# Layer kernel on 8 cores: tiles 5 to 8 take the first block of the first feed-forward layer inside pass 0

## What was changed

Pass 0 now takes block 0 (pieces 0 to 5) for the tiles 0 to 4 and for the tiles 5 to 8 of pass 1 as well: pieces 0 to 3 for the first tiles, then the same for the others, then 4 and 5 in turns. Both sets of down products of block 0 follow behind the first piece of block 1. Pass 1 has the blocks 1 to 3 only, 16 pieces. The pieces are numbered anew by their loads. The rows of tiles 5 to 8 are loaded by sync's queue early in pass 0 and normed there; their hidden values lie in the memory of the scores (`HID2` in `SC`). WIN and WOUT are loaded in turns, each every 12.4 units, from early in pass 0; WOUT had been loaded in pass 1. The table `gu0` changes: block 0 is stored in pass 0, most other pieces in pass 1, four in pass 3.

```diff
@@ -29,6 +29,33 @@
 NPASS = len(PASSES)
 
 
+def reused(s, b):
+
+    return s == 1 and b == 0
+
+
+GU_LOADS = [(s, c) for s in range(NPASS) for b in range(4) for c in BLOCKS[b] if not reused(s, b)]
+WD_LOADS = [(s, b) for s in range(NPASS) for b in range(4) if not reused(s, b)]
+
+
+def gu_number(s, c):
+    return GU_LOADS.index((0, c) if reused(s, 0) and c in BLOCKS[0] else (s, c))
+
+
+def wd_number(s, b):
+    return WD_LOADS.index((0, b) if reused(s, b) else (s, b))
+
+
+def last_up(n):
+    s, c = GU_LOADS[n]
+    return ("up", 1, c, 0) if s == 0 and c in BLOCKS[0] else ("up", s, c, len(pass_groups(s)) - 1)
+
+
+def last_down(n):
+    s, b = WD_LOADS[n]
+    return ("down", 1, 0, pass_tiles(1)[-1], 1) if (s, b) == (0, 0) else ("down", s, b, pass_tiles(s)[-1], 1)
+
+
 def first_tiles(g):
 
     return list(range(0, 5)) if g == 0 else list(range(4 * g + 1, min(NT, 4 * g + 5)))
...
@@ -64,14 +91,14 @@
 
 
 AT = {
-    "gu0": (1, 1, 0, 1, 0, 0, 1, 1, 0, 0, 1, 1, 3, 1, 1, 1, 0, 1, 1, 3, 1, 1),
+    "gu0": (0, 0, 0, 0, 0, 0, 1, 1, 3, 1, 1, 1, 3, 1, 1, 3, 1, 1, 3, 1, 1, 1),
     "gu1": (5, 4, 4, 2, 3, 3, 5, 3, 3, 3, 2, 3, 5, 3, 3, 4, 5, 3, 3, 4, 4, 4),
     "wd0": (0, 1, 1, 3),
     "wd1": (1, 3, 5, 4),
-    "win": (55.59, 7.41),
-    "wout": (0.41, 2.84),
-    "tables": 84.93,
-    "pool": 94.01,
+    "win": (5.6, 12.4),
+    "wout": (11.8, 12.4),
+    "tables": 104.93,
+    "pool": 112.01,
     "gfin": 27.35,
     "through": (3.8, 10.79),
     "start0": 1.26,
...
@@ -141,15 +168,28 @@
 def units(s):
 
 
+    def chunk(ps, c):
+        return [(kind, ps, c, gi) for gi in range(len(pass_groups(ps))) for kind in ("gate", "up")]
+
+    def downs(ps, b):
+        return [("down", ps, b, t, nh) for t in pass_tiles(ps) for nh in range(2)]
+
     out = []
     for b, chunks in enumerate(BLOCKS):
+        if s == 0 and b == 0:
+            for ps, c in ((0, 0), (0, 1), (0, 2), (0, 3), (1, 0), (1, 1), (1, 2), (1, 3), (0, 4), (1, 4), (0, 5), (1, 5)):
+                out += chunk(ps, c)
+            continue
+        if reused(s, b):
+            continue
         for ci, c in enumerate(chunks):
-            for gi in range(len(pass_groups(s))):
-                out.append(("gate", s, c, gi))
-                out.append(("up", s, c, gi))
-            if ci == 0 and (b > 0 or s > 0):
-                ps, pb = (s, b - 1) if b > 0 else (s - 1, 3)
-                out += [("down", ps, pb, t, nh) for t in pass_tiles(ps) for nh in range(2)]
+            out += chunk(s, c)
+            if ci == 0 and (s, b) == (0, 1):
+                out += downs(0, 0) + downs(1, 0)
+            elif ci == 0 and (s, b) == (1, 1):
+                out += downs(0, 3)
+            elif ci == 0:
+                out += downs(s, b - 1) if b > 0 else downs(s - 1, 3)
     if s == NPASS - 1:
         out += [("down", s, 3, t, nh) for t in pass_tiles(s) for nh in range(2)]
     return out
...
@@ -240,16 +280,17 @@
         fills = units(s)
         places = []
         for x, u in enumerate(fills):
-            if u[0] == "up" and u[3] == len(pass_groups(s)) - 1:
-                places.append((x + 0.1, ("load_gu", s * NCH + u[2] + 4)))
-                for kept_s, kept_c in [divmod(s * NCH + u[2] + 2, NCH)]:
-                    if kept_s < NPASS and gu_keep(kept_s, kept_c):
-                        places.append((x + 0.2, ("keep_gu", kept_s * NCH + kept_c)))
+            if u[0] == "up" and u == last_up(gu_number(u[1], u[2])):
+                n = gu_number(u[1], u[2])
+                places.append((x + 0.1, ("load_gu", n + 4)))
+                if n + 2 < len(GU_LOADS) and gu_keep(*GU_LOADS[n + 2]):
+                    places.append((x + 0.2, ("keep_gu", n + 2)))
                 for kept_b in range(4):
-                    if u[2] == BLOCKS[kept_b][3] and wd_keep(s, kept_b):
-                        places.append((x + 0.3, ("keep_wd", s * 4 + kept_b)))
-            if u[0] == "down" and u[3] == pass_tiles(u[1])[-1] and u[4] == 1:
-                places += [(x + 0.1 + 2.1 * part, ("load_wd", u[1] * 4 + u[2] + 1, part)) for part in range(3)]
+                    if u[2] == BLOCKS[kept_b][3] and (s, kept_b) in WD_LOADS and wd_keep(s, kept_b):
+                        places.append((x + 0.3, ("keep_wd", wd_number(s, kept_b))))
+            if u[0] == "down" and u == last_down(wd_number(u[1], u[2])):
+                n = wd_number(u[1], u[2])
+                places += [(x + 0.1 + 2.1 * part, ("load_wd", n + 1, part)) for part in range(3)]
             if u[0] == "down" and u[2] == 3 and u[4] == 1 and PASSES[u[1]][0] == 1:
                 t = u[3]
                 places += [(x + 0.5, ("sq", t, 3)), (x + 1.0, ("rstd", t, 3)), (x + 3.1, ("final", t)),
...
@@ -258,10 +299,15 @@
                     places.append((x + 12, ("load_h", t + HS)))
         if s == 0:
             places += [(0.5, ("flip", 3, 0)), (1.5, ("flip", 4, 0))]
-            places += [(7.2, ("load_wd", 0, 0)), (8.2, ("load_wd", 0, 1)), (9.2, ("load_wd", 0, 2)), (AT["tables"], ("load_const", 3)), (AT["pool"], ("load_const", 1))]
+            for i, t in enumerate(pass_tiles(1)):
+                places += norm_steps(t, 0, 6.4 + 1.9 * i)
+            places += [(2.1 + 3 * n, ("keep_gu", n)) for n in range(2) if gu_keep(*GU_LOADS[n])]
+            places += [(5.2, ("load_h", t)) for t in pass_tiles(1)]
+            places += [(9.3, ("load_wd", 0, 0)), (14.3, ("load_wd", 0, 1)), (19.3, ("load_wd", 0, 2)), (AT["tables"], ("load_const", 3)), (AT["pool"], ("load_const", 1))]
             places += [(AT["win"][0] + AT["win"][1] * i, ("load_win", i)) for i in range(8)]
+            places += [(AT["wout"][0] + AT["wout"][1] * i, ("load_wout", i)) for i in range(8)]
         if s == 1:
-            places += [(2.5, ("scale_pool",)), (AT["gfin"], ("load_const", 4))] + [(AT["wout"][0] + AT["wout"][1] * i, ("load_wout", i)) for i in range(8)]
+            places += [(2.5, ("scale_pool",)), (AT["gfin"], ("load_const", 4))]
         through = [j for j, item in enumerate(THROUGH) if item[0] == s]
         for i, j in enumerate(through):
             x = AT["through"][0] + (len(fills) - AT["through"][1]) * i / len(through)
...
@@ -285,18 +331,13 @@
                 k = max(i for i in range(len(room)) if room[i] <= w)
                 places.append((k + (w - room[k]) / (room[k + 1] - room[k]) - 0.001, st))
 
-        nxt = s + 1 if s == 0 else s + 1 if layer == 1 and s + 1 < NPASS else None
+        nxt = s + 1 if layer == 1 and s + 1 < NPASS else None
         if nxt is not None and PASSES[nxt][0] == 0:
             new = pass_tiles(nxt)
-            first = 40.0 if s == 0 else 6.0
-            room = len(fills) - 8.0 - first
             sets = [x for x, u in enumerate(fills) if u[0] == "down" and fills[x - 1][0] != "down"]
             for i, t in enumerate(new):
-                x = first + room * i / len(new) if s == 0 else sets[i] + 9.4
-                if nxt > 1:
-                    places.append((sets[i] - 0.1, ("load_xs", t)))
-                else:
-                    places.append((x - 16.0, ("load_h", t)))
+                x = sets[i] + 9.4
+                places.append((sets[i] - 0.1, ("load_xs", t)))
                 places += norm_steps(t, 0, x)
 
         if s + 1 < NPASS and hosted(s + 1) is not None and 1 <= hosted(s + 1) <= 6:
...
         SC = sb("SC", [128, 8, 385], F32)
+        HID2 = SC[:].rearrange("p a b -> p (a b)").bitcast(BF16)[:, 0:3072].rearrange("p (c n) -> p c n", c=6)
         P = sb("P", [128, 8, 388], BF16)
...
@@ -515,9 +554,9 @@
         def last_xs(before):
             return [t for t in xs_tiles if first_pass_of(t) <= before][-2:]
 
-        def first_copy_use(ps, written):
-
-            return not any(PASSES[q][0] == PASSES[ps][0] for q in range(written + 1, ps))
+        def first_copy_use(ps, written, b):
+
+            return not any(PASSES[q][0] == PASSES[ps][0] and not reused(q, b) for q in range(written + 1, ps))
 
         def gu_written(layer, c):
             p = GU_WRITTEN[layer][c]
...
-            s, c = divmod(n, NCH)
-            return ("up", s, c, len(pass_groups(s)) - 1)
-
-        def last_down(n):
-            s, b = divmod(n, 4)
-            return ("down", s, b, pass_tiles(s)[-1], 1)
-
-        def hid_slot(s, c):
-            return gu_number(s, c) % HIDS
+        def hidden(s, c):
+            if reused(s, 0) and c in BLOCKS[0]:
+                return HID2[:, c, :]
+            return HID[:, gu_number(s, c) % HIDS, :]
 
         def first_pass_of(t):
             return PASSES.index((0, 0 if t < 5 else (t - 1) // 4))
...
@@ -948,25 +981,26 @@
             stepped = 0
             for s in STEPS:
                 kind = s[0]
-                if kind == "load_gu" and s[1] < NPASS * NCH and gu_cast_load(*divmod(s[1], NCH)):
+                if kind == "load_gu" and s[1] < len(GU_LOADS) and gu_cast_load(*GU_LOADS[s[1]]):
                     n = s[1]
-                    ps, c = divmod(n, NCH)
+                    ps, c = GU_LOADS[n]
```

(76 more changed lines are left out.)

3 lines of the change are left out of this document (1 added, 2 removed).

## What the kernel has to compute

```python
D_MODEL, SEQ, D_FF, BATCH = 1024, 4096, 2816, 8
def swiglu(x, w_gate, w_up, w_down):
    return (jax.nn.silu(x @ w_gate) * (x @ w_up)) @ w_down
...
h = h + 0.5 * swiglu(rms_norm(h, ffn1_norm[l]), ffn1_w_gate[l], ffn1_w_up[l], ffn1_w_down[l])
u = rms_norm(h, mix_norm[l]) @ w_in[l]
...
h = h + jnp.concatenate([a, p], axis=-1) @ w_out[l]
h = h + 0.5 * swiglu(rms_norm(h, ffn2_norm[l]), ffn2_w_gate[l], ffn2_w_up[l], ffn2_w_down[l])
return rms_norm(h, final_norm)
```

## The kernel as it stood

| | us |
|---|---|
| time before, median of 3 runs | 2313.93 (2313.47 to 2715.33) |
| the profiled execution, its own time | 2323.83 |
| its span on the slowest core (core 3) | 2322.2 |
| spans of the 8 cores | 2300.9 to 2322.2 |
| TensorE (PE) busy | 2260.6 (97%) |
| VectorE (DVE) busy | 1363.7 (59%) |
| ScalarE (ACT) busy | 794.6 (34%) |
| GpSimd (POOL) busy | 464.7 (20%) |

### Profiler output for the unedited kernel

The page is one execution under the profiler, slowest core; times in us unless marked ns, Lnnn a source line. Parts: engine busy times, 40 slices in busy tenths (PEclk is TensorE's granted clock), DMA queues, the critical chain, the costliest instruction groups (busy, mean ns, idle before and its releaser), DMA issues.

```text
span 2322.2 us, 40569 instructions; the slowest of 8 cores (2300.9 to 2322.2 us)
## 1 busy us (share of the span) xinstructions
PE 2260.6 (97%) x12980; PEld 1128.9 (49%) x12980; DVE 1363.7 (59%) x2356; ACT 794.6 (34%) x1532; POOL 464.7 (20%) x821
## 2 busy tenths in 40 slices
PE   5999999999999999999999999999999999999998
PEld 4564544445444455445454445444454455554443
DVE  3455664466645666456754576645765467667644
ACT  2123541134411344124531244312443125534311
POOL 2122331223301322002210032101321012213100
PEclk9999999999999999999999999999999999999999
DMA  8999878988777945545335453354534454333353
GB/s 163 187 175 227 186 164 167 160 228 240 177 204 175 288 137 141 181 160 182 104 118 179 149 183 107 108 173 154 192 96 149 147 180 156 119 110 115 122 174 126
DMA packets 131852, 377.30 MB, mean 162 GB/s; under 512 B 12336, under 2 KB 12848, under 8 KB 131648
## 3 DMA queue, kind: packets, MB, share of 16 engines
q1 hardware_dynamic: 93056, 261.13, 34.2%
q0 software_dynamic: 38160, 113.56, 25.1%
q10 hardware_dynamic: 432, 0.02, 0.0%
HBM read 395.89 MB, written 51.38 MB: 193 GB/s over the span
## 4 chain that ended last, share of the span: by engine, by line
PE 90%; DMA 6%; issue 1%; ACT 1%; DVE 1%; POOL 1%; DVEq 0%; POOLq 0%; ACTq 0%; SPq 0%
PE ps L604 48%; PE ps L618 26%; PE ps L717 5%; PE ps L642 3%; DMA WGU<-wgu 3%; PE ps L647 2%; PE ps L682 2%; PE ps L629 2%; PE ps L670 1%; PE ps L694 1%; DMA WD<-wd 1%; DMA WGU<-wgu1b 1%; DMA H<-x 1%; DMA XS<-x 1%; DMA wgu1b<-WGU 0%
## 5 line engine op out<-in xcount | busy, mean ns | idle before, releaser
L604 PE MATMUL ps<-XNT,WGU 128*128 128x512 bf16 (+2 forms) x5984 | 1270.1, 368 | 20.6 <-DMA WGU<-wgu 13.3
L604 PEld LDWEIGHTS ps<-XNT,WGU 128*128 128x128 bf16 x5984 | 576.0, 98 | 630.5 <-issue 45.0
L618 PE MATMUL ps<-WD,HID 128*128 128x512 bf16 x2816 | 640.5, 380 | 5.3 <-DMA WD<-wd 4.3
L737 ACT ACTIVATE TH<-ps 128x512 f32<-128x512 f32 (+1 forms) x374 | 213.7, 571 | 1019.7 <-PE ps L604 1019.4
L823 DVE SCALAR_TENSOR_TENSOR SG<-TH,ps 128x512 bf16<-128x512 f32 (+1 forms) x374 | 244.9, 655 | 424.1 <-ACT TH L737 423.3
L840 DVE SCALAR_TENSOR_TENSOR H<-ps,H 128x512 f32<-128x512 f32 x512 | 348.8, 689 | 211.3 <-PE ps L618 205.0
L618 PEld LDWEIGHTS ps<-WD,HID 128*128 128x128 bf16 x2816 | 270.7, 98 | 332.0 <-issue 21.8
L828 DVE TENSOR_TENSOR HID<-ps,SG 128x512 bf16<-128x512 f32 (+1 forms) x374 | 247.0, 660 | 147.6 <-PE ps L604 123.3
L1045 POOL TENSOR_SCALAR SS<-SS 128x1 f32<-128x1 f32 x128 | 38.7, 302 | 1053.4 <-ACT JUNK L744 1051.3
L794 ACT ACTIVATE P<-SC,NM 128x385 bf16<-128x385 f32 (+1 forms) x256 | 154.3, 606 | 91.4 <-DVE NM L896 90.3
L891 DVE SCALAR_TENSOR_TENSOR SC<-ps,MASK 128x384 f32<-128x384 f32 (+1 forms) x256 | 128.0, 542 | 47.2 <-PE ps L670 46.9
(11 more groups left out here) (76 smaller groups left out, 1236.3 us busy)
## 6 DMA issues: line engine op xcount, KB each, us to landing
WGU<-wgu2b SPq DMA_DIRECT2D x144, 512.0 KB, 3.9
WGU<-wgu1b SPq DMA_DIRECT2D x136, 512.0 KB, 3.9
WGU<-wgu POOLq DMA_DIRECT2D x72, 512.0 KB, 9.0
WD<-wd2b SPq DMA_DIRECT2D x69, 512.0 KB, 4.5
WD<-wd1b SPq DMA_DIRECT2D x61, 512.0 KB, 5.1
WD<-wd POOLq DMA_DIRECT2D x30, 512.0 KB, 9.2
out<-H POOLq DMA_DIRECT2D x28, 512.0 KB, 5.6
H<-x POOLq DMA_DIRECT2D x27, 512.0 KB, 7.6
```

Of the source, the lines that this page charges most:

```text
L604: i = e.matmul(out=PS[bank(*s)][:, 0:nn], lhsT=w[:, 0 if kind == "gate" else 1, k, :], rhs=XNT[ps % 2][:, k, o:o + nn], start=(k == 0), st ...
L618: i = e.matmul(out=PS[bank(*s)][:], lhsT=HID[:, hid_slot(ps, c), li * 128:(li + 1) * 128], rhs=WD[:, ci, nh * 512:(nh + 1) * 512], start=( ...
L737: e.activation(out=TH[:, k % 2, 0:nn], in_=PS[bank(*s)][:, 0:nn], func=AF.Tanh, scale=0.5).then_inc(tanh_done, 1)
```

## Expected

The prediction took the kernel as bound by TensorE, busy 97% of the span. It summed 2313.9 − 11.3 − 3 − 2 + 5 + 2 + 2 to about 2307, took 2305 us for possible smaller hidden gaps, range 2294 to 2316.

## Timing with the edit

Run time stayed within half a per cent, up by 0.45%.

The changed kernel took 2328.40 us (median of 6 runs), the kernel before 2316.85 us beside it. The ratio is 1.0045, with a 95% interval of 1.0033 to 1.0057: slower by about 10 us, where 2305 us and a gain of 9 us had been forecast. Runs far above the others (2583.5 and 2639.18 us here, 2715.33 us of before) have one die at a lower clock and are left out of the ratios.

A forecast was written before the change was run, and what follows sets the result against it.

The forecast's parts named there:

- 2 us for the shorter slack of the chains: Pass 1: the same attention work on 16 pieces, not 22, with VectorE staying below TensorE, adds 2 us.
- half of the 4.0 us of idle time: Pass 1, window 210:240 us: half of TensorE's 4.0 us idle time there goes away, taking off 2 us.
- 11.3 us of waits for cast weight pieces: Windows 35:60 and 90:120 us: TensorE's two waits for cast weight pieces, the longest 8.3 us, go, taking off 11.3 us.
- 3 us of clock: Windows 35:60 and 90:120 us: granted clock is 0.94; without the waits about 3 us of that returns.
- 5 for the stops at the rows of tiles 5 to 8: Inside pieces 2 and 3: rows loaded late on full DMA engines, and four norm chains, make TensorE wait, adding 5 us.
- 2 for a later load of piece 4: Piece 4 is asked for about 10 us before it is needed, against 12.4 us to land, adding 2 us.
- strongest case against itself: Turns of tiles 5 to 8 stop TensorE some 12 us; compressed attention in pass 1 costs 10 us more: about 2322 us.

## Review

### Why the prediction was wrong

The prediction had the changed kernel 9 us faster, at 2305 us; it is 10 us slower. Its sum had two halves, and both were off in the same direction.

**The main cause: TensorE's idle time in pass 1.** The prediction said that the first group's attention and projection work would fit beside 16 weight pieces as it had beside 22, since VectorE was busy 22 of 30 us at most there, and it put 2 us for the shorter slack of the chains. It also took 2 us off as half of the 4.0 us of idle time between 210 and 240 us. The step that failed is this price. The 4.0 us were those of one core, the slowest; the mean of the eight was 1.4 us. Measured on the mean of the eight cores, and set right for the 31.1 us of matmuls that moved out of it, pass 1 went from 177.3 to 185.5 us: 8.2 us lost. Of these, 6.8 us are idle time of TensorE (3.9 us before, 10.7 after). On one core its waits in that pass went from 2.9 to 10.2 us, all of them for normed rows, projected queries, keys and values, probabilities and their transposes, none for a DMA, while VectorE was busy 63% of the stretch in both kernels and ScalarE 45% and then 48%. With only the packing added to the kernel before, and the weights, passes and loads left as they were, the same waits appeared at nearly the same lengths (9.1 us against 2.8 on one core), pass 1 took 193.7 us in place of 177.3, and the kernel ran at 1.0066 (1.0053 to 1.0080) of its time. These 16.4 us are twice what pass 1 lost in the changed kernel. On that core 6.3 us are the added waits; 4.8 us are waits for weight pieces in the first part of the pass, which had no attention work left, and 4.6 us are longer busy time at a granted clock of 0.98 against 1.00.

The prediction looked at whether an engine was full. What counted was how far a turn in TensorE's order stands behind the step that it needs. These distances are shares of the pass, so taking 144 of its 538 large feed-forward matmuls away took 30% off each of them, while a chain takes as long as before. At the last transposes of the pass the chain behind the output products took 5.9 us in one kernel and 6.1 us in the other; 24 matmuls stood in that gap before the change and 16 after it, and the wait went from 0.69 to 2.69 us. TensorE stopped there although the 16 matmuls behind the turn, the last piece of pass 1, do not use these rows: its program has them in that order. Setting only the last turns of the pass wider brought their waits from 5.5 to 2.9 us on one core and pass 1 from 155.0 to 153.0 us on the same chip, which agrees with this, though the whole kernel did not get measurably faster (2327.97 us against 2328.45); it also made another wait of the pass longer, from 1.4 to 3.7 us. Moving norm transposes later and projections earlier made the pass 7 us longer. How much of the 8 us better turns could win back stays open, and so does the part of a locally fuller VectorE: between 310 and 340 us it was busy 23.75 of 30 us on one core, against 20.23 before.

**Pass 0: the gain was there and was spent.** The prediction took off 11.3 us of waits for cast weight pieces and 3 us of clock, and added 7 us: 5 for the stops at the rows of tiles 5 to 8 and 2 for a later load of piece 4. The first term was near: those waits fell to 3.2 us on the slowest core, and from 10.6 to 1.7 us on the mean of the eight. The price of the new rows was too low: on the slowest core the five stops at their turns are 9.4 us, against 5 forecast, and on the mean the waits for normed and transposed rows rose by 8.2 us, nearly all that was won. The clock did not come back between 40 and 60 us, where the granted clock went from 0.83 to 0.86 on one core and from 0.87 to 0.77 on another: the idle time there had only changed its reason. From 20 us to the end of pass 0 it was 0.97 and then 0.98 on the mean of the cores. Piece 4 caused no wait on the slowest core. With the moved matmuls set right, pass 0 took 175.4 us against 175.5, by one trace of each kernel. Asking for the rows of tiles 5 to 8 first and setting their turns later made pass 0 4.6 us shorter, left pass 1 at 154.6 us (154.4 in the changed kernel), and the kernel at 1.0003 (0.9993 to 1.0013) of the time before. By ratio that is 10 us, twice what the stages show. Beside that run the kernel before was itself slower (2324.4 us, against 2316.2 in the first measurement), and the changed kernel was not run there, so the difference is not settled.

**The other outcome that the prediction named.** As the strongest case against itself it gave 12 us of stops at the turns of tiles 5 to 8 and 10 us for the compressed attention, together 2322 us. It had both places right, and the prices near (9.4 and 8.2 us), and chose the lower ones for its sum. The rows of the kernel before do not decide between the two.

**What the prediction had no term for.** It named the eight parts of WOUT only as load that comes into pass 0. The short pass 1 needs them there: with WIN and WOUT loaded at their old places the changed kernel took 1.0132 (1.0116 to 1.0148) of the time before, and on one core TensorE stood still for 17.2 us at the first use of WOUT.

**What stays open.** The stages place 6.8 us of loss on the mean of the cores: 8.2 us in pass 1, 0.1 and 1.3 us won back in pass 0 and in the rest. The ratio says 10 us (1.0045, 1.0033 to 1.0057; 1.0046 when measured again). A gap of the same kind shows in the one trace of the kernel before: its cores have a mean span of 2311.6 us, while in 16 runs beside the repeated measurement they had 2306.6 us, against 2317.2 us for the changed kernel. Where those 5 us lie is not shown, so pass 0 may have lost some time too; that it broke even is shown for the traces alone. The changed kernel's own stages repeat: 174.6 and 186.1 us, set right in the same way, in a second trace of it.

On what to do with such a kernel the Trainium skill, "Perfetto Trace Analysis", section "Optimization Strategies", says to "optimize those engines that are blocking the critical path". The traces here agree that the blocking counts, and show that the blocking engine can be half idle: ScalarE ended 8.2 of the 10.2 us of waits in pass 1 of one core and was busy 48% of that time.

### What to carry to other kernels

When matmuls are moved out of a stage that hides another chain of work, cost the stage that they leave as well: see how many microseconds lie between each dependent turn and its cause, shrink them by the share of work taken away, and compare them with the chain's own length, whatever the busy shares are. When a wait for weights is removed by other work that needs its own loads, look at when those loads are asked for; here asking for four of them earlier, with their turns set later, was worth 4.6 us. Compare the two orders at places that both of them reach, with the moved work set right, and over all cores, before naming a cause, and check that a trace is as long as the runs it stands for.

### What the runs showed of the hardware

Neighbouring cores do not run alike. Taken in pairs, 0 and 1, 2 and 3, 4 and 5, 6 and 7, the odd core took longer each time in the profile before, by 11 to 20 us (2303.0 and 2318.0, 2305.4 and 2322.2, 2300.9 and 2320.4, 2306.1 and 2317.2 us), and in the profile after, the four pairs were 9 to 19 us apart, with the later one on either side (cores 0 and 1: 2313.5 and 2324.7 us, cores 4 and 5: 2325.8 and 2306.5 us). Part of this is there at the end of pass 1, which cores 2 and 3 of before reached at 349.8 and 360.4 us. So a wait that is read from the slowest core alone can be that of the later one of a pair. That the pair shares a path to memory was not measured here; the Trainium skill, "HBM Reference", section "Specifications (TRN2)", says that the two cores of a domain share its bandwidth, and no run here with one core alone shows it.
